# Unmixing the convolution branch on TensorE and ScalarE instead of by transfers, with four buffers of squares and the variance taken ahead of the residual work

## What was changed

The eight transfers of `unmix` are gone. `unmix_phases` multiplies, on TensorE behind gate 2, `zp` by the even and by the odd columns of the identity, 16 products of 256 columns in all, into the four banks of pairs E and A, and ScalarE copies the four banks to `zT`. The squares of chunks 2 and 3 go to the two pooling window buffers, so that GpSimd no longer waits for VectorE between squares. VectorE takes one residual ahead of the variance, one between its two passes over `yb`, the other two behind, and all four row statistics after that. The modulation products move to bank `C[0]` and behind the first two pooling projections, their result behind three row statistics of VectorE, and the load of their weights ahead of the wait for the normalised rows. The loads of tile 1's rows wait for `t_g` instead of standing behind `unmix`.

```diff
--- before.py
+++ after.py
@@ -171,6 +171,11 @@
     o_yg = [o_xs + NXS * 4096] + [o_h1 + 2048 + 2048 * i for i in range(3)]
     yg = [at("yg%d" % i, o_yg[i], [P, T])[:, :] for i in range(NY)]
 
+    def squared(it, c):
+        if c < 2 or it == 0:
+            return nrm[2 if c == 0 else 3]
+        return win2[c - 2][:, 0:T]
+
     identf = at("identf", o_s, [P, NTAB])
     zeros = at("zeros", o_w, [P, 8, PAD], BF16)
     g1b = at("g1b", o_ln1, [P, D])
@@ -196,7 +201,6 @@
     q_x2 = [sig("q_x2_%d" % i, 16) for i in range(2)]
     q_zero = sig("q_zero", 16)
     q_glu = [sig("q_glu%d" % c, 16) for c in range(4)]
-    q_z = [sig("q_z%d" % u, 64) for u in range(2)]
     q_tap = [sig("q_tap%d" % c, 64) for c in range(4)]
     q_x1 = [sig("q_x1_%d" % s, 16) for s in range(NSUB)]
     q_h2 = [sig("q_h2_%d" % i, 16) for i in range(2)]
@@ -210,11 +214,12 @@
     t_mod, t_rg = sig("t_mod", 1), sig("t_rg", 1)
     t_tr = sig("t_tr", 4)
     t_a1, t_p, t_conv, t_stat = sig("t_a1", 8), sig("t_p", 4), sig("t_conv", 4), sig("t_stat", 1)
-    t_g, t_pw, t_o = sig("t_g", 16), sig("t_pw", 16), sig("t_o", 8)
+    t_perm, t_g, t_pw, t_o = sig("t_perm", 4), sig("t_g", 16), sig("t_pw", 16), sig("t_o", 8)
     t_u, t_d = sig("t_u", 44), sig("t_d", 8)
 
     a_set = sig("a_set", 2)
     a_sig, a_ub, a_conv, a_ms, a_z = sig("a_sig", 4), sig("a_ub", 4), sig("a_conv", 8), sig("a_ms", 3), sig("a_z", 8)
+    a_zt = sig("a_zt", 4)
     a_gate, a_xn, a_xn2 = sig("a_gate", 16), sig("a_xn", 4), sig("a_xn2", 4)
     a_ln1, a_ln2, a_ln0, a_lnf = sig("a_ln1", 2), sig("a_ln2", 2), sig("a_ln0", 4), sig("a_lnf", 8)
     a_ht, a_hat = sig("a_ht", 8), sig("a_hat", 4)
@@ -241,9 +246,6 @@
 
     def k_res(it):
         return 2 * it + 4 if it < last else 2 * last + 3
-
-    def q_z_all(it, u):
-        return q_z[u].sem, 64 * (it + 1)
 
     def slot_here(s, k):
         return q_xr[s].sem, 16 * (k + 1)
@@ -267,7 +269,7 @@
     conv_bank = A + B
     banks_tr = C + E
     bank_mean, bank_sq = C
-    bank_mod = E[0]
+    bank_mod = C[0]
 
     def pair_o(it, s):
         return (out_pair if it < last else out_pair_last)[s]
@@ -326,15 +328,6 @@
                             in_=glu_d[2 * c * P:(2 * c + 2) * P, x0:x0 + 268].rearrange("(g p) t -> p g t", g=8)).then_inc(
                     q_tap[c].sem, 16)
 
-        def unmix(it):
-
-            for u in range(2):
-                e.wait_ge(*a_z.at(it, 4 * u + 3))
-                for h in range(2):
-                    for w in range(2):
-                        e.dma_start(out=zT[64 * h:64 * h + 64, 2 * u:2 * u + 2, w * HB:(w + 1) * HB],
-                                    in_=zp[w::2, 4 * u + h:4 * u + 4:2, :]).then_inc(q_z[u].sem, 16)
-
         def store_x1(it, s):
             r0 = it * T + s * P
             e.wait_ge(*(v_ap.at(it, 2 * s + 1) if it < last else p_ap.at(0, 2 * s + 1)))
@@ -367,7 +360,7 @@
                 if it == 1 and c > 0:
                     load_out_weight(3 + c)
             if it == 0:
-                unmix(0)
+                e.wait_ge(*t_g.at(0, 3))
                 for s in range(NSUB):
                     load_front(1, s)
 
@@ -382,7 +375,6 @@
             if it > 0:
                 for s in range(NSUB):
                     load_res(it - 1, s)
-                unmix(it)
             if it == 1:
                 e.wait_ge(*v_fold.at(0, 7))
                 for i in range(2):
@@ -618,6 +610,20 @@
             free[bank_mean] = v_z.at(it, 3)
             free[bank_sq] = v_var.at(it, 0)
 
+        def unmix_phases(it):
+
+            for c in range(4):
+                b = (E + A)[c]
+                e.wait_ge(*free[b])
+                for w in range(2):
+                    for h in range(2):
+                        mm = e.matmul(ps[64 * h:64 * h + 64, b, w * HB:(w + 1) * HB], lhsT=identb[:, w::2],
+                                      rhs=zp[:, 2 * c + h, :], start=True, stop=True, tile_position=(0, 64 * h))
+                        if w == 0:
+                            mm._wait_ge(*a_z.at(it, 2 * c + h))
+                mm.then_inc(t_perm.sem, 1)
+                free[b] = a_zt.at(it, c)
+
         def gate(it, j):
             pair = gate_pair[j]
             for w in range(2):
@@ -633,8 +639,8 @@
             for c in range(4):
                 mm = e.matmul(ps[:, bc, :], lhsT=wpw[:, c, j * P:(j + 1) * P], rhs=zT[:, c, :],
                               start=(c == 0), stop=(c == 3))
-                if j == 0 and c % 2 == 0:
-                    mm._wait_ge(*q_z_all(it, c // 2))
+                if j == 0:
+                    mm._wait_ge(*a_zt.at(it, c))
             mm.then_inc(t_pw.sem, 1)
             free[bc] = v_gate.at(it, 2 * j)
             e.wait_ge(*free[bd])
@@ -682,11 +688,11 @@
                 free[pair[1]] = a_sig.at(it, c)
                 if it == 1 and c == 1:
                     mod_rows(2, ada_a, C)
-                if it > 1 and c == 1:
-                    mod_quad(it - 2)
             for g in range(4):
                 if it == 0:
                     e.wait_ge(q_win[4 + g // 2].sem, 16)
+                if it > 1 and g == 2:
+                    mod_quad(it - 2)
                 proj(it, 8 + g, pool_bank[g]).then_inc(t_p.sem, 1)
                 free[pool_bank[g]] = a_ub.at(it, g)
             if it > 0:
@@ -710,6 +716,8 @@
             gate(it, 2)
             if it == 0:
                 idle_products(12, E[0])
+            unmix_phases(it)
+            if it == 0:
                 e.wait_ge(q_wpw.sem, 16)
                 e.wait_ge(q_wpool.sem, 16)
             if it > 0:
@@ -932,6 +940,9 @@
                 e.activation(out=zp[:, k, :], in_=yb[:, k, :], func=AF.Silu,
                              scale=cols[:, C_LNAG + k:C_LNAG + k + 1], bias=cols[:, C_LNAB + k:C_LNAB + k + 1])._wait_ge(
                     *v_z.at(it, 4 + k // 2)).then_inc(a_z.sem, 1)
+            for c in range(4):
+                e.activation(out=zT[:, c, :], in_=ps[:, (E + A)[c], :], func=AF.Copy)._wait_ge(
+                    *t_perm.at(it, c)).then_inc(a_zt.sem, 1)
             gates(it, 2)
             if it > 0:
                 rstd(a_ln1, it - 1, 0, lnt[:, 1, :], mv1[:, :, 1], rs1[:, :], v_ln1.at(it - 1, 11))
@@ -1110,7 +1121,7 @@
                 e.tensor_tensor(out=nrm[0], in0=nrm[0], in1=here, op=ALU.add)._wait_ge(
                     *v_sum.at(it, 2 * c - 4)).then_inc(v_sum.sem, 1)
                 e.wait_ge(*p_sq.at(it, c))
-                e.tensor_tensor(out=nrm[2], in0=nrm[2], in1=nrm[3], op=ALU.add)._wait_ge(
+                e.tensor_tensor(out=nrm[2], in0=nrm[2], in1=squared(it, c), op=ALU.add)._wait_ge(
                     *v_sum.at(it, 2 * c - 3)).then_inc(v_sum.sem, 1)
 
         def presum_halves(it):
@@ -1158,8 +1169,6 @@
                     e.tensor_tensor(out=g1b[:, hs], in0=ps[:, C[h], :], in1=g1b[:, hs], op=ALU.add)._wait_ge(
                         q_brow.sem, 16).then_inc(v_row.sem, 1)
                 e.wait_ge(*v_row.at(0, 1))
-            if it > 1:
-                mod_quad_out(it - 2)
             gate_glu(it, 2)
             if 1 < it < last:
                 front_stats(ahead, 0)
@@ -1172,6 +1181,8 @@
                 front_stats(ahead, 1)
             if 0 < it < last:
                 front_stats(ahead, 2)
+            if it > 1:
+                mod_quad_out(it - 2)
             if it == 1:
                 fold(2)
             pool_out(it, 0)
@@ -1206,9 +1217,7 @@
                     presum(it, c)
                 presum_halves(it)
             if it > 0:
-                for s in range(2):
-                    mix_res(it - 1, s)
-                    mix_norm(it - 1, s)
+                mix_res(it - 1, 0)
             e.wait_ge(*a_ms.at(it, 0))
             e.tensor_tensor(out=nrm[0][:, 0:HB], in0=ps[:, bank_sq, 0:HB], in1=nrm[0][:, 0:HB], op=ALU.subtract)._wait_ge(
                 *t_stat.at(it, 0)).then_inc(v_var.sem, 1)
@@ -1218,6 +1227,8 @@
                                 op=ALU.subtract).then_inc(v_z.sem, 1)
             if it == 0:
                 pool_out(it, 2)
+            else:
+                mix_res(it - 1, 1)
             e.wait_ge(*a_ms.at(it, 2))
             for c in range(4):
                 both = yb[:, 2 * c:2 * c + 2, :]
@@ -1226,8 +1237,8 @@
             if it > 0:
                 mix_res(it - 1, 2)
                 mix_res(it - 1, 3)
-                mix_norm(it - 1, 2)
-                mix_norm(it - 1, 3)
+                for s in range(NSUB):
+                    mix_norm(it - 1, s)
             for j in range(KC):
                 gate_products(it, j)
                 if it == 0 and j == 0:
@@ -1348,9 +1359,9 @@
                 if c == 0:
                     for k in range(4):
                         e.wait_ge(q_glu[k].sem, 16 * (it + 1))
-                elif c > 1:
+                elif c > 1 and it == 0:
                     e.wait_ge(*v_sum.at(it, 2 * c - 3))
-                e.tensor_tensor(out=nrm[2 if c == 0 else 3], in0=here, in1=here, op=ALU.mult)._wait_ge(
```

(11 more changed lines are left out.)

## What the kernel has to compute

```
proj = (layer_norm(x)*(1+sc1) + sh1) @ w_in
a_val, a_gate, u_pool, gate_a, gate_b = split(proj)
ya = causal_dwconv(a_val*sigmoid(a_gate), w_dw_a) + b      # 31 taps, 512 channels
ya = silu(layer_norm(ya, ln_a_g, ln_a_b)) @ w_pw_a         # norm over the 512 channels
yb = (multi-scale causal pool(u_pool) @ w_pool) * pool_scale
mix = (sigmoid(gate_a)*ya + sigmoid(gate_b)*yb) @ w_out
x = layer_norm(ALPHA*x + g1*mix)
h = layer_norm(x)*(1+sc2) + sh2
v, gt = split(causal_dwconv(h @ w_up, w_dw_f))
x = layer_norm(ALPHA*x + g2*((gelu(gt)*v) @ w_down))
```

## The kernel as it stood

| what | value |
|---|---|
| median of three runs | 1767.03 us (1758.25 to 1832.23) |
| the profiled execution, its own time | 1754.78 us |
| span of its slowest core in the profile | 1752.3 us (cores 1733.0 to 1752.3) |
| granted TensorE clock, mean of a core | 0.967 to 0.972 |
| busy: TensorE, VectorE, ScalarE, GpSimd | 91%, 70%, 48%, 33% of the span |
| chain that ended last | PE 60%, DVE 15%, DMA 10%, ACT 7%, POOL 4% |
| of it, the transfers `sb_zT<-sb_zp` | 5% |
| ScalarE, sigmoid of 128x512 from PSUM (L874) | 596 ns mean |

### Its profile

One profiled execution on the slowest core, in us unless ns is written; L12 is line 12 of the kernel. 1 busy time (PEld: TensorE's weight loads), 2 busy tenths in 40 slices (PEclk: granted clock), 3 DMA queues, 4 the chain that ended last, 5 costly groups with the idle time before them and its releaser, 6 DMA issues.

```text
span 1752.0 us, 24746 instructions; the slowest of 8 cores (1733.0 to 1752.3 us)
## 1 busy us (share of the span) xinstructions
PE 1591.2 (91%) x8570; PEld 737.4 (42%) x8570; DVE 1230.1 (70%) x1775; ACT 847.1 (48%) x1619; POOL 580.5 (33%) x776
## 2 busy tenths in 40 slices
PE   2838889898989898969999999999999999999998
PEld 1414434343434343424344444444444444444443
DVE  2134676767676767558786969869699697796986
ACT  2226535354444445342663845627537365374460
POOL 1231434242424242423450522404315134052240
PEclk9969999998999999989999999999999999999999
DMA  9993646574748384787872211222222222221101
GB/s 174 162 187 100 167 128 164 109 184 96 195 85 206 72 210 82 185 173 180 179 205 86 91 49 67 84 70 76 67 85 85 61 79 78 85 85 49 73 1 60
DMA packets 132986, 200.21 MB, mean 114 GB/s; under 512 B 41136, under 2 KB 90544, under 8 KB 130992
## 3 DMA queue, kind: packets, MB, share of 16 engines
q1 hardware_dynamic: 116368, 155.91, 30.8%
q0 software_dynamic: 7792, 38.54, 13.7%
q10 hardware_dynamic: 8704, 4.20, 0.9%
HBM read 180.47 MB, written 56.14 MB: 135 GB/s over the span
## 4 chain that ended last, share of the span: by engine, by line
PE 60%; DVE 15%; DMA 10%; ACT 7%; POOL 4%; issue 3%; SPq 2%; ACTq 0%; DVEq 0%; POOLq 0%
PE ps L747 30%; PE ps L761 15%; PE ps L590 11%; DMA sb_zT<-sb_zp 5%; PE ps L634 3%; POOL sb_sq L1353 2%; DVE sb_st L1013 2%; DVE sb_xr L1038 2%; DMA sb_ada_b<-wada 2%; ACT sb_xb L811 2%; DVE sb_xr L1048 1%; DVE sb_yb L1217 1%; DMA sb_xr<-x 1%; SPq L335 1%; DVE sb_xr L1036 1%
## 5 line engine op out<-in xcount | busy, mean ns | idle before, releaser
L747 PE MATMUL ps<-sb_hT,sb_wup 128*128 128x512 bf16 x2816 | 612.6, 380 | 3.5 <-DVE sb_xr L1048 3.4
L747 PEld LDWEIGHTS ps<-sb_hT,sb_wup 128*128 128x128 bf16 x2816 | 276.1, 98 | 338.5 <-DVE sb_xr L1048 3.9
L590 PE MATMUL ps<-sb_hT,sb_win 128*128 128x512 bf16 x1792 | 402.5, 382 | 12.2 <-DVE sb_modcols L1073 10.6
L761 PE MATMUL ps<-sb_wdn,sb_gT 128*128 128x512 bf16 x1408 | 305.2, 379 | 1.3 <-POOL sb_gT L1445 1.3
L590 PEld LDWEIGHTS ps<-sb_hT,sb_win 128*128 128x128 bf16 x1792 | 175.3, 99 | 230.5 <-DVE sb_modcols L1073 13.5
L1445 POOL TENSOR_TENSOR sb_gT<-sb_yg,sb_sc 128x512 bf16<-128x512 f32 x176 | 224.3, 1276 | 52.2 <-ACT sb_yg L963 51.1
L761 PEld LDWEIGHTS ps<-sb_wdn,sb_gT 128*128 128x128 bf16 x1408 | 137.6, 98 | 167.8 <-DVE sb_sc L1257 1.7
L1434 POOL TENSOR_TENSOR sb_mg<-sb_sc 128x512 bf16<-128x512 f32 x64 | 108.1, 1690 | 232.8 <-DVE sb_sc L1090 232.8
L977 ACT ACTIVATE sb_yg<-ps,sb_cols 128x512 f32<-128x512 f32 x176 | 137.8, 783 | 65.6 <-PE ps L747 65.5
L977 ACT ACTIVATE sb_sc<-ps,sb_cols 128x512 f32<-128x512 f32 x176 | 136.1, 774 | 42.9 <-PE ps L747 31.3
L634 PE MATMUL ps<-sb_zT,sb_wpw 128*128 128x512 bf16 x256 | 78.8, 436 | 78.3 <-DMA sb_zT<-sb_zp 76.4
(11 more groups left out here) (117 smaller groups left out, 1524.0 us busy)
## 6 DMA issues: line engine op xcount, KB each, us to landing
sb_xr<-x SPq DMA_DIRECT2D x64, 512.0 KB, 5.1
sb_xs<-x SPq DMA_DIRECT2D x60, 512.0 KB, 4.2
sb_taps<-glu SPq DMA_DIRECT2D x128, 134.0 KB, 5.1
x<-sb_xr SPq DMA_DIRECT2D x32, 512.0 KB, 3.3
out<-sb_xs SPq DMA_DIRECT2D x31, 512.0 KB, 2.6
wsc<-wff POOLq DMA_DIRECT2D x21, 512.0 KB, 6.3
sb_win<-win POOLq DMA_DIRECT2D x14, 512.0 KB, 33.1
sb_wup<-wsc SPq DMA_DIRECT2D x14, 512.0 KB, 17.3
```

Of the source, the lines that this page charges most:

```text
L590: mm = e.matmul(ps[:, b, :], lhsT=win[:, k, kc, :], rhs=hT[it % 2][:, kc, :], start=(kc == 0), stop=(kc == KC - 1))
L747: mm = e.matmul(ps[:, b, :], lhsT=wup[n][:, w, kc, :], rhs=hT[0][:, kc, :], start=(kc == 0), stop=(kc == KC - 1))
L761: mm = e.matmul(ps[:, b, :], lhsT=gT[:, n, s * P:(s + 1) * P], rhs=wdn[:, n, h * 512:(h + 1) * 512], start=(n == 0), stop=(n == NFF - 1))
```

## Measured

Change in run time: -5.2%.

The changed kernel is faster: its time is 0.948 of the kernel before, 95% interval 0.943 to 0.953, or about 92 us of the 1766.7 us that the kernel before took in the same comparison (0.052 x 1766.7). Three of its five executions were disturbed by a lower granted clock on one die and lifted its plain median to 1860.34 us; the ratio leaves them out, and the two others took 1670.27 and 1673.1 us. The profiled execution is the one of 1670.27 us, 84.5 us less than the profiled one before (1754.78 us); it is these 84.5 us that the traces can account for.

A forecast was written before the change was run, and what follows sets the result against it. TensorE sets the pace of the mixing stage, busy 79.7 of a 90 us tile. Removed: 77 + 8 + 10 + 8 - 12 = about 91 us, less 25, leaves about 66 from about 1760: 1696 us, range 1674 to 1724.

The forecast's parts named there:

- The main cause: Mixing stage: TensorE's waits for the transfers back to whole channels, 76.8 us in nine waits, go; 77 us in the sum.
- the modulation column: Mixing stage: TensorE's wait for this column, 10.6 us in six tiles, goes with the other bank and later place.
- the removed waits give back speed: First two branches, behind the removed transfer waits: products take 0.26 instead of 0.50 us, 1.2 us a tile, 8 in all.
- The price of the new products: TensorE's path: 16 half-width products add at most 2.1 us a tile, about half if column halves overlap; 12 us in all.
- their input would be in time: Input of the new products: activation ends some 4 us earlier, and gate 3 covers ScalarE's four copies of about 0.6 us.
- The deduction of 25 us: Taken off the sum: first tile partly waits for weights, and VectorE, four statistics ahead of gate products, sometimes holds TensorE.
- The statistics: TensorE's 12.4 us wait in front of the statistics: about 1 us a tile goes, 8 us in the sum.

## Review

### Why the forecast of about 66 us had the cause right and the size too small

**The main cause.** Before, TensorE stood still in every tile until eight transfers of 64 KB had put the activated rows back into whole channels: 76.8 us in all. The change replaces them by 16 products, which take 1.0 us together, and four copies by ScalarE that run while TensorE works on the next gate, and the waits for these read 0.4 us. With the products and copies alone, and nothing else of the change, the kernel took 0.959 of its time, 73 us less of the 92 us that the whole change brings. With the transfers put back into the changed kernel it took about 31 us more. The 73 and 31 us do not add up to 92 because they overlap: the change also moves a load that had slowed the transfers which it removes.

The forecast was a gain of 66 us, to 1696 us, in a range from 1674 us. The gain is 92 us by the ratio and 84.5 us between the two profiled executions, and the changed kernel's 1670.27 and 1673.1 us lie just under that range.

**Where the 83 us of the mixing stage come from.** Ahead of the first feed-forward product, at 809.9 us before and 726.5 us after, TensorE stood idle for 152.0 us before (809.9 less 657.9 busy) and for 66.4 us after (726.5 less 660.1): 85.6 us less. Of these, 91.4 us are the waits for the transfers (76.8), for the modulation column (10.6) and 4.0 of the 12.4 us ahead of the statistics; 9.4 us came back as longer waits for the taps, and 3.6 us are smaller gaps. TensorE was busy for 2.2 us more, though the new products alone take 8 x 1.0 us, so the others took 5.8 us less. 85.6 less 2.2 are the 83.4 us. The 5.8 us are a lower bound: the profile before holds 4225 products of this stage, where the same products with only the load moved gave 4282, so some of the smaller gaps may be products that are missing from it. The others then took up to 9.4 us less.

**That the removed waits give back speed: right.** The forecast took 8 us for it; the busy times give 5.8 to 9.4 us. The profile of the kernel before shows the granted clock at 0.81 over the 12 us around one such wait, in which TensorE had been idle for 7.0 us, and three products right behind it at 0.50 us each instead of 0.26, about twice the length, which is the 1.2 instead of the 2.4 GHz level. From the first product behind the wait to the next gate 3.4 us passed before (596.30 to 599.67 us) and pass 2.2 us now (540.18 to 542.34 us), so one wait cost 1.2 us behind it. In the changed kernel the tile has a granted clock of 1.00. With 30 unused products in the wait of six tiles the first branch products of a steady tile ran at 0.29 us and the kernel took 0.995 of its time, about 8 us less. The Trainium skill bears on this in "TensorE: Matmul & The Clock Gate", section "What's actually happening": the reduced clock is the default and activity releases it. The runs agree with that: 0.81 around the wait, 1.00 in a tile without it.

**The price of the new products: overstated.** The forecast bounded them by 2.1 us a tile and took about 1.5, 12 us in all. They take 1.0 us in the steady tile, 8 us in all. A product of 512 columns takes 0.216 us at full rate in this trace (32 of them start 6.91 us ahead of what follows), so sixteen of 256 columns, one after the other, would take an estimated 1.7 us. That they take less fits two column halves that overlap.

**That their input would be in time: right.** The forecast had the activation end some 4 us earlier. It ends 10.2 us after the statistics products start (534.6 less 524.4 us), where it was 13.3 us (587.6 less 574.35): 3.1 us earlier. The earlier end mattered little for the new products: without it, with the products and copies alone, they waited 5.4 us in all.

**The deduction of 25 us: the step that failed.** The forecast added up about 91 us, and took 25 off because the first tile would wait for weights instead and because VectorE, with four row statistics ahead of the gate products, would hold TensorE. Neither came. In the first tile the branch products start 11.3 us after the statistics products, against 28.5 us before (107.98 less 96.67, and 123.70 less 95.21 us), and no weight is waited for. In a steady tile VectorE is busy 63 of 80 us, and apart from the wait ahead of the statistics TensorE waits for VectorE in the whole mixing stage once, for 0.9 us. With VectorE's old order, two statistics ahead and two behind, the kernel took 0.954 (0.949 to 0.958), not to be told apart from the changed one. What did come back was something that the forecast did not name: 9.4 us more of waiting for the taps, whose transfers took a median of 6.0 us instead of 4.8 to land. Without the deduction the sum is 91 us, and measured are 92 us by the ratio and 84.5 us in the profiles. That is partly luck, as errors cancel in it: 9.4 us for the taps and about 4 us too much for the statistics on one side, 4 us too much for the products on the other.

**The statistics: half right.** The forecast took 8 of the 12.4 us off. The waits in the steady tiles did vanish, but they were 6.1 us together (0.2 to 1.1 us each). The wait of the first tile rose from 6.3 to 8.4 us, so 4.0 us are gained.

**What the forecast read past.** It counted the wait for the transfers as one thing. In the steady tiles it had two parts, and one of them could be had without the new products. In one steady tile the eight transfers took 3.5 to 8.1 us to land (median 5.8), because the load of the modulation weights started in the same microsecond on another queue:

```profile
585.71 6.12 SPq L335 DMA_DIRECT2D sb_zT<-sb_zp  x8
585.89 0.60 POOL L1327 DMA_DIRECT2D sb_rg<-wada  x1 [12.73 <-DVE sb_yb L1224]
```

With that load moved 12 us ahead and nothing else changed, every transfer of the six steady tiles landed in 2.1 us and the kernel before took 0.982 of its time, 31 us less. With the transfers kept and the rest of the change in place, it took 0.984 with the load late and 0.966 with the load early. TensorE's waits for the transfers in the six steady tiles tell the same:

| transfers kept, six steady tiles | load late | load early |
|---|---|---|
| rest of the kernel as before | 43.2 us | 15.4 us |
| rest of the kernel as changed | 25.1 us | none |

So the load cost 25 to 28 us of waiting and the rest of the change, in which the activation ends 3.1 us earlier, takes 15 to 18 us; which of its parts does so was not tried. In these six tiles the waits can be removed without the identity products. Only in the first and the last tile, 33.7 us together before, did nothing else that was tried remove them: with transfers TensorE still waited 21.2 and 11.6 us there in the changed kernel.

The Trainium skill bears on this in "DMA: Bandwidth & Descriptors", section "Queues, rings and completion order": each DMA engine takes turns between the queues that have work for it, a packet at a time. The 2.1 us without and the median of 5.8 us with the load beside them agree with it in so far as a transfer on its own queue was slowed by a load on another; the taking of turns itself no run here shows.

**What stays open.** Why the transfers are slow in the first and in the last tile was only read, not tried. They took 15.1 to 17.4 us to land in the first tile of the kernel before and 7.2 to 14.6 us in the last. Windows of 98 to 124, 585 to 597 and 766 to 786 us, and, in the same order, what the packets of the GpSimd queue took in them (packets, MB, share of the 16 DMA engines):

```profile
98.00:124.00 26.00, 7.39 (x27) 2.86 (x27) 6.50 (x10) 9.62 (x15) 6.07 (x6) 0.63 1.03 190
585.00:597.00 12.00, 4.99 (x22) 2.15 (x22) 5.50 (x11) 6.76 (x12) 0.60 (x1) 0.81 0.69 132
766.00:786.00 20.00, 4.92 (x21) 1.88 (x21) 4.95 (x10) 6.22 (x11) 0.00 (x0) 0.68 1.10 199
...
q0 software_dynamic: 663, 3.96, 88.5%
q0 software_dynamic: 144, 1.05, 52.6%
q0 software_dynamic: 1667, 3.24, 93.6%
```

The columns are those of the windows view: busy time of TensorE, its weight loads, VectorE, ScalarE and GpSimd, then granted clock, DMA share and GB/s. So these two tiles look like the same collision, only larger: weight loads that GpSimd had issued shortly before (from 78.6 and from 753.6 us, against transfers from 104.0 and 766.2 us) were still moving. No run moved those loads, so it is not known whether transfers would do there too.

The growth of the wait for the taps was not isolated either, but the profiles narrow it: it is 12.8 us before, 12.3 us with the load moved alone, 10.1 us with the products and copies alone, 14.0 us with the transfers kept, the load late and the rest of the change, and 26.1 us when the load is early as well. So it grows only where the early load and the rest of the change meet. The share of the four squares buffers was not isolated. The 10.6 us of the modulation column are shown only by the wait that is there without its move (11.9 us with the identity products alone) and absent with it.

### What to carry to other kernels

When an engine waits for a small transfer, compare its time to landing with the best of its own line before replacing it: here a median of 7.7 us against 2.1 at best pointed to a load issued in the same microsecond, and moving that one load was worth 31 us. The layout change by products against the identity costs the bounding engine 1.0 us in every tile of this kernel, and for each tile it paid most in the first and the last one, where the DMA share was 1.03 and 1.10 and weight loads were under way that no run moved. And a deduction from a sum needs a row of its own: the 25 us taken off here had none.

### What the hardware showed

- A 64 KB transfer between parts of SBUF landed in 2.1 us at best, in a median of 5.8 us in a tile with a 1 MB load beside it on the GpSimd queue, and in 15.1 to 17.4 us in a tile where the time of that queue's packets came to 88.5% of the 16 DMA engines' time.
- Sixteen products of 256 columns with 64 stationary columns each took 1.0 us, less than the estimated 1.7 us one after the other (half of 0.216 us each).
- A wait of 7.0 us on TensorE cost about 1.2 us more behind it, in products at 0.50 instead of 0.26 us: from the first product to the next gate 3.4 us passed, and 2.2 us without the wait.
